# The first half of the event layer's output product as Strassen products among the fillers of an attention

## The chip, the core and the metric

The kernel runs on one core of one Trainium2 chip. The metric is the device time of one launch in microseconds (us). An engine runs its own queue of instructions in the order of the program and waits on semaphores for the others: PE is TensorE (matmuls and transposes into the eight PSUM banks), DVE is VectorE, ACT is ScalarE, POOL is GpSimd, SP is the queue that starts most DMAs. All data are float32.

## The reference

Two blocks work on 512 tokens of width 1024. The first is an attention with a short convolution and a grouped mixture of experts. The second has an even layer, whose two branches are a matrix memory (`mlstm_branch`) and a sparse attention (`nsa_branch`), and an odd recurrent layer. The change concerns the even layer's output product:

```python
def even_layer(h, w_in, ..., w_out):
    proj = h @ w_in + b_in
    m_cols, n_cols = jnp.split(proj, [MLSTM_COLS], axis=-1)
    ya = mlstm_branch(m_cols, ...)          # 512 x 512
    yb = nsa_branch(n_cols, ...)            # 512 x 512, ends in a softmax attention
    return jnp.concatenate([ya, yb], axis=-1) @ w_out     # w_out 1024 x 1024

x = x + y                                   # then the odd layer's norm and products
```

Rows 0 to 511 of `w_out` multiply `ya`, which is there before the attention of `yb` begins. That half of the product, `ya @ w_out[0:512]`, is the "first half" of the title.

## The kernel before

Everything is written by hand, engine by engine. The helpers record all operations, so that the profile shows few lines: L482 is `mm` (every matmul), L485 `tr` (every transpose), L1441 `tt` (every two-tensor operation of DVE), L1452 `stt`, L1468 `copy`, L1525 `ttr` (adds the mask to a bank of scores and takes the row's lowest value), L2828 every activation of ACT, L3490 the load of a weight. A DVE operation waits for the one before it (`own`, L1416).

A float32 matmul of the program stands in the trace as two records of the same size, so x4 in a row is two matmuls.

**The stage around the change** is `stage_d`, whose last part is the attention of `yb`. PE runs it in `softmax_d` (L687), DVE in the loop of its own `stage_d` (L2517), both over the same list of 24 items, six for each of four pairs of heads. The first item of a pair (kind 0) is the attention over compressed keys, the other five are bands of the two other attentions. An item passes through a pipeline, one step after the other:

- step i: PE computes the scores (`score`) into two banks of a ring of three (5, 6, 7); DVE's `lows` takes each bank and so frees it; ACT takes the exponentials; POOL weighs them (`weigh_d`), or for kind 0 DVE does (`weigh`, L2500, signalled as `cp`);
- step i + 2: PE transposes the probabilities (`turn_probs`) into two banks (3, 4), from which DVE (`probs`) and ACT copy one each;
- step i + 3: PE multiplies by the values (`values`, bank 0).

In the first four steps DVE also finishes a gate (`silu_z`, L2475).

**The fillers.** Between these pieces PE runs pieces of the output product, in banks 1 and 2, so that it has work while DVE, ACT and POOL deal with the softmax. `softmax_slots` (L172) spreads a list of pieces over two slots a step: a quota for each step, and one more piece in each of the first `ahead` slots. `FILL_D` (L461) is that table for this attention, and DVE adds up the results in the same table's order. Before the change it holds, at 0.81 pieces a step and four ahead, the groups `e0` (the first half of the product: four token tiles by two column halves, two pieces each, a piece being two matmuls of 128x512) and then `e1` (part of the second half, one piece each). When a group is complete, DVE adds the bank to the running sum `H` (`h_add`, L1518, 128x512).

The products are written in the loop's order on each engine: on DVE a step is `lows`, then `weigh` where it is due, the even slot's additions, `silu_z`, `probs`, and the odd slot's additions; on PE `score`, the even slot's pieces, `turn_probs`, the odd slot's pieces, `values`.

**Weights.** `wring` has four places of 2 MB. During the attention the two halves of `w_out` (`e_o0`, `e_o1`) lie in places 0 and 2, `o_y0` of the next layer goes into place 1 and `o_x0` into place 3. The SP queue starts the last two as soon as `n_z`, the last product before the attention, is through (`load`, L3470).

Of the kernel before, what the change touches and what calls it, by code (L numbers as in the profile page):

```python
# [87 lines left out]
PLACE = {}  # L88
# [33 lines left out]
ROWS_HAD = {"C": 5, "D": 7, "E": 9}  # L122
# [64 lines left out]
def build(nc, T, out):  # L187
    with ExitStack() as ctx:
# [203 lines left out]

        def of_features(key, g):

            w = wslot[PLACE[key][0]].rearrange("p (i k g j n) -> p i k g j n", i=2, k=4, g=2, j=2)
            sumX = nbs[0].rearrange("p (k g n) -> p k g n", k=4, g=2)
            sumY = pj[:, 1, :].rearrange("p (k g n) -> p k g n", k=4, g=2)
            q = dict(B11=w[:, 0, :, :, 1], B12=w[:, 0, :, :, 0], B21=w[:, 1, :, :, 1], B22=w[:, 1, :, :, 0], T1=sumY, T2=sumX)
            q.update(T3=q["B12"], T4=q["B11"])
            return {n: x if g is None else x[:, :, g] for n, x in q.items()}  # L400
# [60 lines left out]
        FILL_D = softmax_slots([("e0", i, h) for i in range(4) for h in range(2)] + [("e1", i, h) for i in range(4) for h in range(2)],  # L461
                               lambda g: {"e0": 2, "e1": 1}[g[0]], 0.81, NIT + 3, 4)


        def tensor(pe):
# [628 lines left out]
            def stage_d():  # L1094
# [142 lines left out]

                def piece(g, p):
                    if g[0] == "e0":
                        _, i, h = g  # L1240
                        if p == 0 and i == 0:
                            weight(f"e_o{h}")
                        if p == 0 and h == 0:
                            evacuated(("y1T", i))
                        out_part(g, i, h, (2 * p, 2 * p + 1), p == 0, p == 1)
# [17 lines left out]
            def stage_e():  # L1263
# [108 lines left out]
                for p in range(1, 4):  # L1372
                    for n in range(11):
                        if (p, n) == (1, 0):
                            pe.wait_ge(S("suma"), 11)
# [37 lines left out]
        def vector(v):  # L1413
# [834 lines left out]
            def stage_d():  # L2248
# [224 lines left out]
                copy(kcd.rearrange("p (g n) -> p g n", g=2), f.ap[:, 0:64].rearrange("p (g n) -> p g n", g=2)[:, :, 0:31], f)  # L2473

# [36 lines left out]
                def piece(g, p):  # L2511
                    if g[0] == "e0":
                        if p == 1:
                            h_add(g[1], g[2], full(*g))
# [948 lines left out]
        def sync(sp):  # L3463
# [6 lines left out]
            def load(key):  # L3470
                s, n, was = PLACE[key]
                if key == "o_x0":
                    was = "n_z"
# [262 lines left out]
```

## Time and profile before

| what | value |
|---|---|
| median of 3 runs | 1633.63 us (1633.06 to 1633.78) |
| the profiled execution | 1634.06 us, of which the span from first to last instruction is 1632.0 us |
| busy: PE, DVE, ACT, POOL | 1620.8, 933.6, 391.8, 205.1 us (99%, 57%, 24%, 13%) |
| chain that ended last | PE 96%, DVE 2% |
| the attention in the span | about 1209 to 1323 us |

"Busy" is the time in which an instruction of the engine was under way. PE is the engine that is nearly always busy, and the chain of waits, followed back from the last instruction, is almost wholly PE's own queue. Times in the rows count from the start of the span; the 2 us outside it are launch and end.

### The profile page before, as it was taken

What the parts mean: (1) busy time and instruction counts of PE and PEld (TensorE: products, weight loads), DVE (VectorE), ACT (ScalarE), POOL (GpSimd) and SP (SyncE); (2) the same over time, 40 slices, a digit from 0 to 9 for tenths busy, and PEclk for the clock granted to TensorE, in tenths of its full rate; (3) what the DMA queues carried; (4) which work ended last, traced back from release to release, by engine and by line L of the source; (5) the groups of instructions that cost most, each with busy time, mean ns of one, the idle gap of its engine ahead of it and who ended that gap; (6) DMA issues with size and microseconds to landing.
All of it is one profiled execution on the core that took longest, in us unless ns stands there. A gap on an engine that the chain in (4) does not pass through costs nothing.

```text
span 1632.0 us, 21303 instructions
## 1 busy us (share of the span) xinstructions
PE 1620.8 (99%) x8341; PEld 1077.0 (66%) x8341; DVE 933.6 (57%) x1581; ACT 391.8 (24%) x702; POOL 205.1 (13%) x267
## 2 busy tenths in 40 slices
PE   9999999999999999999999999999999999999999
PEld 5888888886543334334343887588876668888864
DVE  3665736684522323223233875868656666888863
ACT  3113202001210000000000222340135444554630
POOL 2333310001000000000000110101215430000000
PEclk9999999999999999999999999999999999999999
DMA  7323113234899999999999212412420010311201
GB/s 291 123 71 117 52 52 139 100 159 176 305 407 428 426 427 425 426 427 426 427 428 421 100 65 103 142 65 78 162 111 1 1 65 13 147 61 67 89 2 51
DMA packets 28358, 309.25 MB, mean 189 GB/s; under 512 B 4507, under 2 KB 4795, under 8 KB 10464
## 3 DMA queue, kind: packets, MB, share of 16 engines
q1 hardware_dynamic: 21456, 288.70, 43.5%
q0 software_dynamic: 6800, 19.16, 3.5%
q8 instruction: 68, 1.11, 0.3%
q14 instruction: 34, 0.28, 0.1%
HBM read 307.11 MB, written 4.20 MB: 191 GB/s over the span
## 4 chain that ended last, share of the span: by engine, by line
PE 96%; DVE 2%; ACT 0%; POOL 0%; issue 0%; DVEq 0%; ACTq 0%
PE ps L482 91%; PE ps L485 5%; DVE arena L1441 1%; POOL small L3302 0%; ACT arena L2828 0%; DVE wring L1441 0%; DVE H L1441 0%; DVE arena L1452 0%; DVE small L1456 0%; ACT HT L2828 0%; DVE HT L1468 0%; POOL small L3300 0%; DVE small L1441 0%; DVEq L1418 0%; DVE small L1460 0%
## 5 line engine op out<-in xcount | busy, mean ns | idle before, releaser
L482 PE MATMUL ps<-arena 128*32 128x32 f32 (+9 forms) x2708 | 526.3, 377 | 2.9 <-DVE arena L1452 1.5
L482 PEld LDWEIGHTS ps<-arena 128*64 128x64 f32 (+3 forms) x2708 | 250.9, 152 | 212.4 <-issue 200.6
L482 PE MATMUL ps<-wring,arena 128*64 128x512 f32 (+3 forms) x1256 | 380.6, 528 | 0.5 <-ACT arena L2828 0.5
L1441 DVE TENSOR_TENSOR arena<-ps,arena 128x512 f32<-128x512 f32 (+2 forms) x237 | 156.1, 659 | 350.5 <-PE ps L482 194.1
L482 PE MATMUL ps<-wring 128*128 128x256 f32 x1104 | 249.0, 380 | 0.0
L482 PEld LDWEIGHTS ps<-wring 128*128 128x128 f32 x1104 | 207.9, 190 | 28.4 <-issue 0.8
L482 PEld LDWEIGHTS ps<-wring,arena 128*64 128x64 f32 (+1 forms) x1256 | 162.4, 155 | 91.3 <-issue 82.7
L2828 ACT ACTIVATE arena<-ps 128x512 f32<-128x512 f32 (+4 forms) x138 | 78.5, 569 | 586.4 <-PE ps L485 320.8
L482 PE MATMUL ps<-wring,HT 128*128 128x256 f32 (+1 forms) x704 | 217.2, 459 | 1.4 <-ACT HT L2828 1.4
L1441 DVE TENSOR_TENSOR H<-ps,H 128x512 f32<-128x512 f32 x182 | 125.9, 692 | 85.8 <-PE ps L482 82.8
L482 PEld LDWEIGHTS ps<-wring,HT 128*128 128x128 f32 x704 | 130.3, 190 | 64.5 <-issue 53.5
L482 PE MATMUL ps<-HT,wring 128*128 128x256 f32 (+2 forms) x672 | 171.4, 416 | 0.0
L482 PEld LDWEIGHTS ps<-HT,wring 128*128 128x128 f32 (+1 forms) x672 | 123.5, 188 | 40.3 <-issue 26.2
L2828 ACT ACTIVATE arena<-arena 128x512 f32<-128x512 f32 (+7 forms) x143 | 90.0, 630 | 194.7 <-DVE arena L1441 174.4
L1468 DVE COPY arena<-ps 128x512 f32<-128x512 f32 (+4 forms) x115 | 70.6, 614 | 91.5 <-PE ps L482 71.6
L482 PE MATMUL ps<-HT,arena 128*64 128x512 f32 (+1 forms) x336 | 117.6, 502 | 0.1
L1441 DVE TENSOR_TENSOR arena<-arena 128x512 f32<-128x512 f32 (+10 forms) x175 | 107.7, 615 | 13.7 <-ACT arena L2828 3.8
L485 PEld LDWEIGHTS ps<-con,arena 128*128 128x128 f32 (+2 forms) x713 | 84.4, 155 | 29.0 <-issue 19.5
L485 PE MATMUL ps<-con,arena 128*128 128x128 f32 (+2 forms) x713 | 94.5, 275 | 1.1 <-DVE HT L1468 0.7
L2828 ACT ACTIVATE arena<-arena,small 128x384 f32<-128x384 f32 (+3 forms) x124 | 66.5, 536 | 119.7 <-DVE small L1525 92.9
L482 PEld LDWEIGHTS ps<-HT,arena 128*64 128x64 f32 (+1 forms) x336 | 52.8, 160 | 57.8 <-issue 53.9
L482 PE MATMUL ps<-arena,wring 128*128 128x256 f32 x352 | 78.8, 379 | 0.0
(133 smaller groups left out, 1092.2 us busy)
## 6 DMA issues: line engine op xcount, KB each, us to landing
wring<-in_w SPq DMA_DIRECT2D x47, 2048.0 KB, 21.5
wring<-in_dense SPq DMA_DIRECT2D x38, 2048.0 KB, 8.5
arena<-in_w SPq DMA_DIRECT2D x35, 2048.0 KB, 20.3
HT<-in_w SPq DMA_DIRECT2D x12, 2048.0 KB, 18.5
arena<-in_rows POOLq DMA_DIRECT2D x29, 256.0 KB, 3.8
wring<-in_dense SPq DMA_DIRECT2D x2, 1024.0 KB, 5.1
H<-in_x SPq DMA_DIRECT2D x4, 512.0 KB, 6.5
arena<-in_relb POOLq DMA_DIRECT2D x8, 256.0 KB, 6.3
```

Of the source, the lines that this page charges most:

```text
L482: return nc.tensor.matmul(o, l, r, start=start, stop=stop, skip_group_check=True)
L485: return nc.tensor.transpose(o, i, ident[0:i.shape[0], 0:i.shape[0]])
L1441: done(nc.vector.tensor_tensor(o, a, b, op), tell)
L1468: done(nc.vector.tensor_copy(o, i), tell)
L2828: ins = nc.scalar.activation(o, i, fn, **k)
```

## The change

The groups `e0` become two groups of 14 pieces, one for each column half, by Strassen's scheme in Winograd's form: A (512 tokens by 512) and B (512 by 512) are cut into quarters of 256, seven products of quarters take the place of eight, and sums of quarters of A (S1 to S4) and of B (T1 to T4) go in. A product is two pieces (token tiles), a piece two matmuls of 128x256. Partial results stay in a PSUM bank and DVE adds each of them to all the quarters of `H` in which it counts. The eight sums of A's and B's quarters that need space lie in place 3 of `wring`; so `o_x0`, which is loaded there, has to wait for the last product (`fronts`). T1 and T3 overwrite quarters of the weight. The quota rises from 0.81 to 1.4 pieces a step, and two slots have one more instead of four.

```diff
-        FILL_D = softmax_slots([("e0", i, h) for i in range(4) for h in range(2)] + [("e1", i, h) for i in range(4) for h in range(2)],
-                               lambda g: {"e0": 2, "e1": 1}[g[0]], 0.81, NIT + 3, 4)
+        FILL_D = softmax_slots([("e0", h) for h in range(2)] + [("e1", i, h) for i in range(4) for h in range(2)],
+                               lambda g: {"e0": 14, "e1": 1}[g[0]], 1.4, NIT + 3, 2)
...
 SEVEN = (("a", "A11", "B11"), ("b", "S2", "T2"), ("a", "A12", "B21"), ("b", "S3", "T3"), ("c", "S1", "T1"),
          ("b", "A22", "T4"), ("c", "S4", "B22"))
...
+                def front_seventh(g, p):                                    # PE
+                    h, (n, s) = g[1], divmod(p, 2)
+                    bank, x, y = SEVEN[n]
+                    was = bank in [b for b, _, _ in SEVEN[:n]]
+                    last = bank not in [b for b, _, _ in SEVEN[n + 1:]]
+                    if not s:
+                        if not n:
+                            weight(f"e_o{h}")
+                            evacuated(("y1T", 0), ("y1T", 1))
+                        if x == "A22":
+                            evacuated(("y1T", 2), ("y1T", 3))
+                        if not was:
+                            fill((g, bank))
+                        if y in ("T2", "T1", "T4"):
+                            pe.wait_ge(S("sumw"), saw("sumw"))
+                        if x in ("S2", "S3"):
+                            pe.wait_ge(S("suma"), 8 + int(x[1]))
+                        if was:
+                            pe.wait_ge(S("took"), saw("took"))
+                    f, w = F[g, bank], of_front(h)
+                    for k in range(2):
+                        ins = mm(f.ap[:, 256 * s:256 * s + 256], w[x][:, k, 128 * s:128 * s + 128], w[y][:, k, :],
+                                 not was and not s and not k, last and k == 1)
...
+                for i in (0, 2):                                            # DVE, before the attention
+                    freed(("y1T", i))
+                fronts = [of_front(h) for h in range(2)]
+                w = fronts[0]
+                tt(w["S1"], w["A21"], w["A22"], ADD)
+                tt(w["S2"], w["S1"], w["A11"], SUB, "suma")
+                def front_t23(h):
+                    w, (s, n, _) = fronts[h], PLACE[f"e_o{h}"]
+                    v.wait_ge(S(f"w{s}"), 16 * n)
+                    tt(w["T3"], w["B22"], w["B12"], SUB)
+                    tt(w["T2"], w["T3"], w["B11"], ADD, "sumw")
+                front_t23(0)
+                def front_seventh(g, n):                                    # DVE, after product n
+                    h, f, w = g[1], F[g, SEVEN[n][0]], fronts[g[1]]
...
+                    if n == 0:
+                        add(1, 0)
+                        add(1, 1)
+                        add(0, 1, "took")
+                        tt(w["T1"], w["B22"], w["T2"], SUB, "sumw")
+                        tt(w["T4"], w["B21"], w["T2"], SUB, "sumw")
+                        if not h:
+                            tt(w["S3"], w["A11"], w["A21"], SUB)
+                            tt(w["S4"], w["A12"], w["S2"], SUB, "suma")
+                    elif n == 1:
+                        add(0, 1, "took")
+                    elif n == 2:
+                        add(0, 0, f)
+                    elif n == 5:
+                        add(1, 0, f)
+                    elif n == 6:
+                        add(0, 1, f)
+                    else:
+                        add(1, 1, "took")
+                        if n == 3 and not h:
+                            front_t23(1)
...
                 if key == "o_x0":
-                    was = "n_z"
+                    was = "fronts"
```

Every operation of DVE above works on 512 columns in 128 partitions. The table puts the two groups' 28 pieces into steps 0 to 18 and the `e1` groups into steps 19 to 24; before, `e0` ends in step 14 and `e1` stands in steps 16 to 24.

How the instructions move, as the built programs list them (`wring` holds weights and the new sums, `HT` is A, `con` and `arena` the rest, `ps` the banks; in brackets the semaphores that an instruction waits for, where `freeN` says that bank N has been read out and `fullN` that it is written).

PE, from the fillers after the first item's scores to the first transpose, before:

```order
L482 MATMUL ps1<-wring,HT 128x512 x2
L482 MATMUL ps7<-arena 128x512 [waits free5,free7]
L482 MATMUL ps5<-arena 128x512
L482 MATMUL ps2<-wring,HT 128x512 [waits free2,w2]
L482 MATMUL ps2<-wring,HT 128x512 x3
L482 MATMUL ps1<-wring,HT 128x512 [waits free1,free2]
L482 MATMUL ps1<-wring,HT 128x512
L482 MATMUL ps6<-arena 128x512 [waits free7,free6]
L482 MATMUL ps7<-arena 128x512
L482 MATMUL ps1<-wring,HT 128x512 x2
L485 MATMUL ps3<-con,arena 64x128 [waits cp,free3]
```

And now:

```order
L491 MATMUL ps1<-wring,HT 128x256 x2
L491 MATMUL ps2<-wring 128x256 [waits suma,sumw,free2]
L491 MATMUL ps2<-wring 128x256
L491 MATMUL ps7<-arena 128x512 [waits free5,free7]
L491 MATMUL ps5<-arena 128x512
L491 MATMUL ps2<-wring 128x256 x2
L491 MATMUL ps6<-arena 128x512 [waits free7,free6]
L491 MATMUL ps7<-arena 128x512
L491 MATMUL ps1<-wring,HT 128x256 [waits took]
L491 MATMUL ps1<-wring,HT 128x256
L494 MATMUL ps3<-con,arena 64x128 [waits cp,free3]
```

The scores of item 1 are `ps7` and `ps5`, those of item 2 `ps6` and `ps7`. Between them stood six matmuls of 512 columns; now two of 256 stand there.

DVE, from the copy of the compressed keys to the first item's scores, before:

```order
L1468 COPY arena<-ps5 128x62 [waits free4,full5]
L1441 TENSOR_TENSOR ps5<-ps5,con 128x124 [waits free5,full5]
L1456 TENSOR_REDUCE small<-ps5 128x4 [waits v]
L1441 TENSOR_TENSOR arena<-ps5,small 128x4x31 [waits v]
L1441 TENSOR_TENSOR ps6<-ps6,con 128x124 [waits free5,full6]
```

And now:

```order
L1499 COPY arena<-ps5 128x62 [waits free4,full5]
L1472 TENSOR_TENSOR wring<-HT 128x512 [waits free5,free3,free1]
L1472 TENSOR_TENSOR wring<-wring,HT 128x512 [waits v]
L1472 TENSOR_TENSOR wring<-wring 128x2x256 [waits suma,w0]
L1472 TENSOR_TENSOR wring<-wring 128x512 [waits v]
L1472 TENSOR_TENSOR ps5<-ps5,con 128x124 [waits sumw,full5]
```

Four sums (S1, S2, T3, T2) have come in ahead of the first scores.

DVE, from `silu_z` of step 0 to the weighing of item 0, before:

```order
L1452 SCALAR_TENSOR_TENSOR arena<-arena,pcl 128x512 [waits free6,zm]
L1441 TENSOR_TENSOR H<-ps1,H 128x512 [waits zg,full1]
L1525 ISA arena,small<-ps7,arena 128x512 [waits free1,full7]
L1525 ISA small 128x1
L1525 ISA arena,small<-ps5,arena 128x512 [waits free7,full5]
L1525 ISA small 128x1
L1456 TENSOR_REDUCE small<-arena 128x8 [waits free5,ce]
```

And now:

```order
L1483 SCALAR_TENSOR_TENSOR arena<-arena,pcl 128x512 [waits free6,zm]
L1472 TENSOR_TENSOR H<-ps1,H 128x2x256 [waits zg,seventh]
L1472 TENSOR_TENSOR H<-ps1,H 128x2x256 [waits v] x2
L1472 TENSOR_TENSOR wring<-wring 128x2x256 [waits took]
L1472 TENSOR_TENSOR wring<-wring 128x512 [waits sumw]
L1472 TENSOR_TENSOR wring<-HT 128x512 [waits sumw]
L1472 TENSOR_TENSOR wring<-HT,wring 128x512 [waits v]
L1556 ISA arena,small<-ps7,arena 128x512 [waits suma,full7]
L1556 ISA small 128x1
L1556 ISA arena,small<-ps5,arena 128x512 [waits free7,full5]
L1556 ISA small 128x1
L1487 TENSOR_REDUCE small<-arena 128x8 [waits free5,ce]
```

Where one addition stood ahead of the reading of bank 7, seven operations stand now.

## Rows read from the trace of the kernel before

**Rows 1.** Windows, six steps of the attention: length, then each engine's busy us (instructions).

```profile
1227.55:1254.32 26.77, 26.73 (x196) 16.52 (x195) 17.40 (x53) 14.60 (x40) 14.00 (x21) 1.00 0.01 2
```

**Rows 2.** Timeline of PE (start, length, instructions) at the attention's start.

```profile
1209.08 1.98 PE L482 MATMUL ps<-wring,HT 128*128 128x512 f32 x4
1211.00 1.08 PE L482 MATMUL ps<-arena 64*128 64x31 f32 x16
1212.01 1.98 PE L482 MATMUL ps<-wring,HT 128*128 128x512 f32 x4
...
1214.98 5.42 PE L482 MATMUL ps<-wring,HT 128*128 128x512 f32 x12
1220.33 1.13 PE L482 MATMUL ps<-arena 64*128 64x512 f32 x4
1221.39 1.98 PE L482 MATMUL ps<-wring,HT 128*128 128x512 f32 x4
1223.21 0.60 PE L485 MATMUL ps<-con,arena 128*64 128x128 f32 x4
1223.74 1.14 PE L482 MATMUL ps<-arena 64*128 64x384 f32 x8
...
1234.30 1.09 PE L485 MATMUL ps<-con,arena 128*128 128x128 f32 x8
```

**Rows 3.** Timeline of DVE in the same microseconds; in brackets the idle time ahead.

```profile
1209.63 0.22 DVE L1468 COPY arena<-ps 128x62 f32<-128x62 f32 x1
1212.11 0.29 DVE L1441 TENSOR_TENSOR ps<-ps,con 128x124 f32<-128x124 f32 x1 [2.25 <-PE ps L482]
...
1214.20 0.75 DVE L1452 SCALAR_TENSOR_TENSOR arena<-arena,pcl 128x512 f32<-128x512 f32 x1
1215.06 0.69 DVE L1441 TENSOR_TENSOR H<-ps,H 128x512 f32<-128x512 f32 x1
1215.90 0.69 DVE L1525 CUSTOM_DVE_ANT_0 arena<-ps,arena 128x512 f32<-128x512 f32 x1
...
1216.74 0.69 DVE L1525 CUSTOM_DVE_ANT_0 arena<-ps,arena 128x512 f32<-128x512 f32 x1
...
1217.55 0.41 DVE L1456 TENSOR_REDUCE small<-arena 128x8 f32<-128x248 f32 x1
...
1219.15 0.69 DVE L1441 TENSOR_TENSOR H<-ps,H 128x512 f32<-128x512 f32 x1
...
1225.03 0.56 DVE L1525 CUSTOM_DVE_ANT_0 arena<-ps,arena 128x384 f32<-128x384 f32 x1
...
1227.01 0.75 DVE L1452 SCALAR_TENSOR_TENSOR arena<-arena,pcl 128x512 f32<-128x512 f32 x1
```

**Rows 4.** Timeline of PE later: 256-column matmuls; the first row reads `o_x0`.

```profile
1346.74 3.62 PE L482 MATMUL ps<-HT,wring 128*128 128x256 f32 x16
...
1351.08 24.34 PE L482 MATMUL ps<-HT,wring 128*128 128x256 f32 x112
```

**Rows 5.** Timeline of DVE later: operations back to back, from PSUM, within SBUF.

```profile
1326.38 1.49 DVE L1441 TENSOR_TENSOR H<-ps,H 128x512 f32<-128x512 f32 x2 [2.24 <-PE ps L482]
...
1383.16 2.21 DVE L1441 TENSOR_TENSOR arena<-arena 128x512 f32<-128x512 f32 x3
```

**Rows 6.** Timelines of DVE and PE at the attention's steps 10 and 11.

```profile
1258.45 0.69 DVE L1468 COPY arena<-ps 128x512 f32<-128x512 f32 x1
...
1261.17 1.04 PE L485 MATMUL ps<-con,arena 128*128 128x128 f32 x8
```

**Rows 7.** Page part 6: the dense weights' loads, KB each, us to landing.

```profile
wring<-in_dense SPq DMA_DIRECT2D x38, 2048.0 KB, 8.5
```

**Rows 8.** Windows of PE near 410 us: length, busy, granted clock, DMA.

```profile
408.00:409.00 1.00, 1.00 (x12) 1.00 1.03 426
...
410.00:411.00 1.00, 1.00 (x3) 0.50 0.57 213
```

**Rows 9.** Timeline of PE in those microseconds.

```profile
409.09 5.38 PE L482 MATMUL ps<-arena,pTf 128*128 128x512 f32 x8
```

More of the change, by code:

```diff
@@ L121 @@
 TOOKM_X = 28
-ROWS_HAD = {"C": 5, "D": 7, "E": 9}
+ROWS_HAD = {"C": 5, "D": 7, "E": 11}
 SPOT = {("w_pg0", "a"): 4, ("w_pg0", "d"): 5, ("w_pg1", "a"): 0, ("w_pg1", "d"): 3, ("w_pg0", "b"): 1, ("w_pg1", "b"): 2,
@@ L391, in of_weight, with of_front @@
             return dict(B11=b11, B12=b12, B21=b21, B22=b22, T1=b11, T2=sumW, T3=b12, T4=sumW)
+        def of_front(h):
+            (a11, a21), (a12, a22) = [[HT[:, 2 * i:2 * i + 2, 256 * j:256 * j + 256] for j in range(2)] for i in range(2)]
+            w = wslot[PLACE[f"e_o{h}"][0]].rearrange("p (k n) -> p k n", k=8)
+            (b11, b12), (b21, b22) = [[w[:, 2 * i:2 * i + 2, 256 * j:256 * j + 256] for j in range(2)] for i in range(2)]
+            x = wring[:, 3, :].rearrange("p (x k n) -> p x k n", x=8, k=2)
+            return dict(A11=a11, A12=a12, A21=a21, A22=a22, B11=b11, B12=b12, B21=b21, B22=b22, T1=b11, T3=b12,
+                        T2=x[:, 4 + 2 * h], T4=x[:, 5 + 2 * h], **{f"S{n + 1}": x[:, n] for n in range(4)})
         def of_features(key, g):
@@ L1236, in out_part @@
                     return f
+                def front_seventh(g, p):
[21 more added lines that the diff above has]
+                                 not was and not s and not k, last and k == 1)
+                    if s:
+                        ins.then_inc(f.full if last else S("seventh"), 1)
+                        used["fronts"] = f
                 def piece(g, p):
                     if g[0] == "e0":
[L1240 to L1245, printed above, removed]
+                        front_seventh(g, p)
                     elif g[0] == "e1":
@@ L1374, in stage_e @@
                         if (p, n) == (1, 0):
-                            pe.wait_ge(S("suma"), 11)
+                            pe.wait_ge(S("suma"), 13)
                         group(p, n)
@@ L2473, in stage_d, with add @@
                 copy(kcd.rearrange("p (g n) -> p g n", g=2), f.ap[:, 0:64].rearrange("p (g n) -> p g n", g=2)[:, :, 0:31], f)
+                for i in (0, 2):
[12 more added lines that the diff above has]
+                    h, f, w = g[1], F[g, SEVEN[n][0]], fronts[g[1]]
+                    if n in (2, 5, 6):
+                        v.wait_ge(f.full, f.at)
+                    else:
+                        heard("seventh")
+                    x = f.ap.rearrange("p (s n) -> p s n", s=2)
+                    def add(i, j, tell="v"):
+                        o = H[:, 2 * i:2 * i + 2, h * 512 + 256 * j:h * 512 + 256 * j + 256]
+                        tt(o, x, o, ADD, tell)
+                    if n == 0:
[15 more added lines that the diff above has]
+                        add(0, 1, f)
+                    else:
+                        add(1, 1, "took")
+                        if n == 3 and not h:
+                            front_t23(1)
                 def silu_z(i):
@@ L2512, in piece @@
                     if g[0] == "e0":
-                        if p == 1:
-                            h_add(g[1], g[2], full(*g))
+                        if p % 2:
+                            front_seventh(g, p // 2)
                     else:
```

## The prediction

> **What bounds it now.** I read the windows first, then the timelines of PE and DVE side by side. Over six steps of this attention PE is busy 26.73 of 26.77 us [rows 1], and in the first steps each row of PE begins where the one before it ends [rows 2]. So PE bounds the kernel here: a matmul saved is time saved, a wait of PE is time lost. DVE is busy 17.40 of the same 26.77 us [rows 1]. That average says little, since what matters is when each bank is read. At the start DVE is idle 2.25 us [rows 3], until PE delivers the first scores at about 1212; then it has operations without a break while PE works through three filler pieces in a row (the row x12) before the scores of item 2 [rows 2]. Those fillers are the cover of DVE's first steps.
>
> **The matmuls.** Three pieces with their neighbour's start take 5.35 us and one piece 1.82 us [rows 2]: two pieces more cost 3.53, so 1.76 each, and a break in the stream costs about 0.06. A 256-column record takes 24.34 / 112 = 0.217 us [rows 4], and a new piece has four: 0.87, with a break 0.93. Before, 16 pieces stood in 14 runs: 13 x 1.82 + 5.35 = 29.0 us. Now 28 stand in 27: 28 x 0.87 + 27 x 0.06 = 26.0. The gross gain is 3.0 us. Without any cost of breaks in the new stream it would be 4.6; with 0.08 for a break, which a lone piece shows if a 512-column record is just two of 256, it would be 2.4.
>
> **DVE's operations.** Eight `h_add`s go; 18 additions to `H` and 12 sums come, 22 more operations. An addition from PSUM takes 1.49 / 2 = 0.745, one within SBUF 2.21 / 3 = 0.737 [rows 5]: I take 0.74 for both. The lower end is 0.69, the busy time of one alone [rows 3], the upper 0.84 from the start of an `h_add` to the next start [rows 3]. In all that is 16 us more on an engine with 9.4 us free in 26.8 [rows 1]; on average it fits, so place decides.
>
> **The walk through the start.** DVE ends the copy of the compressed keys at 1209.85 [rows 3], as before. Its four sums end at 1212.81. The six small operations on the first scores, 2.09 us [rows 3], end at 1214.90, `silu_z` (0.86 to the next start) at 1215.76. Then come the seven operations after product 0, to 1220.94, and only then `lows` of item 1, whose first half frees bank 7 after 0.69, at 1221.63.
>
> PE starts its first piece at 1209.08, the first scores at 1210.01, and ends the second piece at 1211.9. The third piece needs T2 of 1212.81: a wait of 0.9. The scores of item 1 then wait 0.1 for bank 5; with 1.06 us [rows 2] they end at 1214.90, the next piece at 1215.83. The scores of item 2 need bank 7: **a wait of 5.8 us**, to 1221.63, where they started at 1220.33 before [rows 2]. So the work that was cover, 5.35 us of fillers, is now 0.93, and what it covered has grown.
>
> PE goes on: scores 1.06, piece 0.93, at 1223.62. `cp` comes after the second half of `lows` and the weighing (0.84 + 0.81 + 1.60 by the starts of [rows 3]) at 1224.19: 0.6 of wait. The transposes (0.53) and a piece end at 1225.65. The scores of item 3 need bank 6: DVE adds (0.74), runs `silu_z` (0.86) and reads for 0.69, to 1226.48: 0.8 of wait.
>
> DVE is still behind, so I follow it alone: the rest of these `lows` to 1227.44, `silu_z` and the addition of product 2 to 1229.04, `lows` of item 3 (1.98 by [rows 3]) and `silu_z` to 1231.88, the copy of the first transposed probabilities to 1232.62, the like `lows` of item 4 to 1234.60, then the three operations after product 3 (an addition, T3, T2), 2.22 us, to 1236.82, and a copy, to 1237.56. The transposes of item 3 wait for that copy's bank. Before, they started at 1234.30 [rows 2]. PE, which waits 0.3 at the transposes before for the same reason, would be there about 0.9 earlier, so DVE sets this time. **The transposes come 3.26 us later than before**, and all waits up to there are in that number.
>
> What is left to do differs too. Before, 8 `e0` pieces remained, each a run of its own: 8 x 1.82 = 14.6 us. Now 19 remain: 19 x 0.93 = 17.7 us. That is 3.1 us more. Together the kernel is 6.4 us behind on the same remaining work.
>
> **The second burst.** In step 10 the first product of the other half brings five operations, 3.7 us, ahead of DVE's copy. That copy ended at 1259.14 and the transposes that need its bank started at 1261.17, 2.03 later [rows 6]. PE has 0.97 us more ahead of them (three pieces where one stood: 2.79 against 1.82). 3.70 - 2.03 - 0.97 = 0.7 us of wait; 0 if DVE arrives earlier, 1.7 if those pieces do not help. Elsewhere one or two additions a step go into 1.57 us of free time a step [rows 1], and I take 0.2 for small waits (0 to 1).
>
> **The load of `o_x0`.** It moves from the start of the attention to the end of the last product, in step 18 of 27 and so near 1300. The first matmul that reads it starts at 1346.74 [rows 4], and such a load lands in 8.5 us [rows 7]. It costs nothing. Behind it on SP's queue stands `o_x1`, whose place is free only after the attention, before as now. If it were late, PE would wait at that matmul.
>
> **The clock.** PE's granted clock was 1.00 through the attention [rows 1]. Near 410 us, after a stretch of very short matmuls, it fell to 0.50 [rows 8], 1.2 instead of 2.4 GHz, and eight 512-column records took 5.38 us [rows 9], where eight at 12 in 5.42 [rows 2] take 3.6: 1.8 lost. A wait of 5.8 us may bring such a fall. As PE waits for DVE 0.6, 0.8 and about 1.2 us afterwards, those 1.8 fit into waits that are there anyway, and I add 0 (up to 1.8).
>
> The Trainium skill, page "TensorE: Matmul & The Clock Gate", section "Part 1: The HAM clock gate (the 'warmup' mystery)", says that an idle array falls back to half its clock and returns after sustained work. By that rule the fall is certain rather than possible, and short broken work after it could keep the clock low; the sum would stay as it is for one fall and be that of the second rival below for a long one. No idle time as long stands in this trace.
>
> **The sum.** 3.26 + 3.1 + 0.7 + 0.2 = +7.3 us. Against the profiled execution, 1634.06, that is 1641.4; that execution was 0.43 over the median, and I give the time against the median 1633.63: **1640.9 us**. With the bounds: DVE's 16 new operations up to that copy at 0.69 give -0.8, at 0.84 +1.6; the breaks -1.2 to +0.4; the second burst and small waits -0.9 to +1.8; the clock up to +1.8. All low gives 1638.0, all high 1646.5, which is the likeliest case's own range.
>
> **The rivals.**
> - *The cover holds.* If DVE were through with bank 7 by the time PE asks for it, 1215.8, only the gross gain of 3.0 us would be left: 1630.6. For break-even, the waits to the third item's scores (0.9 + 0.1 + 5.8 + 0.6 + 0.8 = 8.2) must shrink to 3.0, through the 12 operations that stand in that path: each would have to cost 0.31 instead of 0.74. For it speaks DVE's idle time of 2.25 us at 1209.86 [rows 3], which takes up most of the first four; against it that a 124-column operation takes 0.29 [rows 3] and 512 columns 0.69. Chance 0.05.
> - *The clock stays low.* If it is half from 1221.6 until the waits end, about 1232.6, PE does 5.5 us of work in 11 us where the walk has 9.3 (11 less waits of 0.6, 0.8, 0.3). It is late by 3.8, less the 0.9 that it had to spare at item 3's transposes: 2.9 more, 1643.8. For it: the work there is broken by waits. Against it: after the fall near 410 us the clock was back within the eight records. Chance 0.15.
> - *The sums within SBUF are cheaper than that row.* Of the 16 operations 10 read SBUF alone; at half the price the item 3 transposes come 3.7 us earlier, and with the second burst gone the sum is +2.9: 1636.5, no difference that can be told. For it: they are short strides in few tiles. Against: the 0.737 of [rows 5], equal to that from PSUM. Chance 0.10.
> - The forecast has the remaining 0.70.
>
> **The numbers.** A measurement of this kernel can tell about 0.2%, 3.3 us: under 1630.4 is faster, above 1636.9 slower. The forecast's cases and the clock's are slower but for some 0.04 at their lower end; the cheap sums are nearly all "same", with 0.02 slower; the first rival lies on the edge of faster, 0.03 there and 0.02 same. So faster 0.03, same 0.14, slower 0.83. The range reaches from 1636.0, which leaves out the first rival and part of the third, to 1646.5, which takes in the low clock and nearly all the bounds.
>
> **What would show it.** In the changed profile: a wait of PE of 5 to 6 us on DVE, at the 128x512 scores about 12.7 us after the first filler piece, with DVE's three additions to `H` and four sums into `wring` in that time; two waits under 1 us beside it; the transposes of item 3 at about 1237.6; the rest of the attention ending about 7 us later than 1323; the load of `o_x0` near 1300 with no wait after it. I am wrong if PE's rows at the start join without a gap, if the DVE sums take much less than 0.7 us, or if most of the loss stands in steps after 5.

## The result and the profile after

The changed kernel takes **1641.61 us** in the median of 5 runs, the kernel before 1633.63 in its 5 runs beside them: a ratio of 1.0054, 95% interval 1.004 to 1.0068. It is slower by 8.0 us. The ratios here and below are of the undisturbed executions, which leaves out two of e5's eleven (4373.95 and 8898.39 us), and are not quotients of the medians. The profiled execution of the changed kernel has a span of 1639.8 us (before 1632.0).

To compare runs, I count the attention from the row of the 31x31 matmuls just ahead of it to the products just behind it: 1208.73 to 1323.33 before, 114.60 us; 1208.29 to 1331.04 now, 122.75. The difference of 8.15 us is as much as the whole loss. In this execution the stage begins 0.44 us earlier than in that of before, so times are given from that row on where two runs are compared.

PE at the attention's start, as in [rows 2]; in brackets the wait ahead of a row:

```profile
1208.29 0.42 PE L491 MATMUL ps<-con,arena 31*64 31x31 f32 x8
1208.64 1.13 PE L491 MATMUL ps<-wring,HT 128*128 128x256 f32 x4
...
1212.59 1.10 PE L491 MATMUL ps<-wring 128*128 128x256 f32 x4 [0.67 <-issue]
1213.68 1.13 PE L491 MATMUL ps<-arena 64*128 64x512 f32 x4
1214.74 1.13 PE L491 MATMUL ps<-wring 128*128 128x256 f32 x4
1221.58 2.08 PE L491 MATMUL ps<-arena 64*128 64x512 f32 x4 [5.71 <-DVE small L1556]
1223.59 2.07 PE L491 MATMUL ps<-wring,HT 128*128 128x256 f32 x4
1225.46 1.06 PE L494 MATMUL ps<-con,arena 128*64 128x128 f32 x4
...
1237.86 1.09 PE L494 MATMUL ps<-con,arena 128*128 128x128 f32 x8 [0.23 <-DVE arena L1499]
...
1265.15 1.09 PE L494 MATMUL ps<-con,arena 128*128 128x128 f32 x8 [0.98 <-DVE arena L1499]
...
1331.04 10.57 PE L491 MATMUL ps<-wring,HT 128*128 128x512 f32 x24
```

DVE in the same microseconds, as in [rows 3]:

```profile
1209.55 0.69 DVE L1472 TENSOR_TENSOR wring<-HT 128x512 f32<-128x512 f32 x1
1210.28 0.69 DVE L1472 TENSOR_TENSOR wring<-wring,HT 128x512 f32<-128x512 f32 x1
1211.08 1.42 DVE L1472 TENSOR_TENSOR wring<-wring 128x512 f32<-128x512 f32 x2
...
1215.55 2.14 DVE L1472 TENSOR_TENSOR H<-ps,H 128x512 f32<-128x512 f32 x3
1217.72 1.42 DVE L1472 TENSOR_TENSOR wring<-wring 128x512 f32<-128x512 f32 x2
1219.17 0.69 DVE L1472 TENSOR_TENSOR wring<-HT 128x512 f32<-128x512 f32 x1
1219.90 0.69 DVE L1472 TENSOR_TENSOR wring<-HT,wring 128x512 f32<-128x512 f32 x1
1220.74 0.69 DVE L1556 CUSTOM_DVE_ANT_0 arena<-ps,arena 128x512 f32<-128x512 f32 x1
...
1235.45 1.56 DVE L1472 TENSOR_TENSOR wring<-wring 128x512 f32<-128x512 f32 x2
1237.11 0.69 DVE L1499 COPY arena<-ps 128x512 f32<-128x512 f32 x1
```

The reader is to see one thing first: PE's 5.71 us ahead of item 2's scores end 0.15 us after the DVE row of 1220.74, which reads bank 7, and ahead of that row stand the seven operations of product 0, from 1215.55 to 1220.59, with gaps of at most 0.04 us. Where three pieces, 5.35 us, were the cover [rows 2], there is now one of about 1 us.

Windows of the changed kernel (length, then busy us of PE, of PEld, which is PE's loading of weights, of DVE, ACT and POOL, each with its instructions; PE's granted clock; the DMA's share and GB/s), the last one in the microseconds of [rows 1]:

```profile
1219.00:1220.00 1.00, 0.00 (x0) 0.00 (x0) 0.93 (x3) 0.00 (x0) 0.00 (x0) 1.00 0.00 0
...
1224.00:1225.00 1.00, 1.00 (x3) 0.76 (x3) 0.96 (x2) 0.00 (x0) 0.89 (x3) 0.50 0.00 0
...
1227.00:1228.00 1.00, 1.00 (x5) 0.54 (x6) 0.90 (x3) 0.91 (x4) 0.00 (x0) 1.00 0.00 0
```

```profile
1227.55:1254.32 26.77, 26.51 (x216) 19.32 (x215) 21.37 (x58) 15.57 (x42) 14.82 (x23) 1.00 0.00 1
```

DVE's busy time in these microseconds has grown from 17.40 to 21.37 us; the changed kernel is some 4 us behind in them, so they are not quite the same steps. PE had stood still since 1215.9. Its granted clock fell from 1.00 to 0.50 (2.4 to 1.2 GHz) after 1220 and was back at 1227. That is why the rows from 1221.58 on take twice their usual time and why no wait stands between them (shown by e2 below).

### The profile page after: what moved, and what is told of

It reads as the page before. It is cut to its first block, busy times and chain, and to the rows that moved or that the text cites. A ratio compares the mean times of both kernels' runs of the same rounds, so it can differ in the third digit from the quotient of the medians.

```text
span 1639.8 us, 21439 instructions
## 1 busy us (share of the span) xinstructions
PE 1619.3 (99%) x8389; PEld 1084.5 (66%) x8389; DVE 949.1 (58%) x1603; ACT 391.8 (24%) x702; POOL 205.8 (13%) x267
## 4 chain that ended last, share of the span: by engine, by line
PE 92%; DVE 4%; DMA 2%; ACT 1%; issue 0%; POOL 0%; DVEq 0%; SPq 0%; ACTq 0%
PE ps L491 87%; PE ps L494 5%; DMA wring<-in_w 2%; DVE arena L1472 2%; DVE wring L1472 1%; DVE H L1472 0%; ACT arena L2905 0%; POOL small L3379 0%; DMA H<-in_x 0%; DVE arena L1483 0%; DVE arena L1556 0%; DVE small L1487 0%; DVE HT L1499 0%; DVE arena L1499 0%; ACT HT L2905 0%
## 5 line engine op out<-in xcount | busy, mean ns | idle before, releaser
L491 PE MATMUL ps<-wring 128*128 128x256 f32 x1168 | 266.1, 381 | 0.7 <-issue 0.7
L491 PEld LDWEIGHTS ps<-wring 128*128 128x128 f32 x1168 | 218.7, 190 | 32.7 <-issue 4.1
L491 PE MATMUL ps<-wring,HT 128*128 128x256 f32 (+1 forms) x688 | 201.4, 444 | 1.6 <-ACT HT L2905 1.6
L1472 DVE TENSOR_TENSOR H<-ps,H 128x512 f32<-128x512 f32 x192 | 132.8, 692 | 88.1 <-PE ps L491 84.4
```

The source lines that it names most:

```text
L491: return nc.tensor.matmul(o, l, r, start=start, stop=stop, skip_group_check=True)
L1472: done(nc.vector.tensor_tensor(o, a, b, op), tell)
```

## The experiments

Each was timed beside the kernel before on the same chip, but not all on one (e1 to e4, e5 to e8, e9 to e11 and e12 had a chip each), so runs are compared with each other by their attention. "Transposes" is the start of item 3's transposes, counted like the attention from the 31x31 matmuls.

| run | median us | ratio to before, 95% interval | transposes | attention |
|---|---|---|---|---|
| before | | | 25.57 | 114.60 |
| the change | 1641.61 | 1.0054, 1.004 to 1.0068 | 29.57 | 122.75 |
| e1_late_burst | 1642.35 | 1.0049, 1.0036 to 1.0063 | 29.56 | 122.73 |
| e2_warm | 1641.57 | 1.0048, 1.0034 to 1.0062 | 29.56 | 122.73 |
| e3_no_sums | 1634.99 | 1.0005, 0.9996 to 1.0014 | 24.39 | 116.31 |
| e4_load_late | 1633.86 | 1.0000, 0.9991 to 1.0009 | 25.57 | 114.60 |
| e5_hybrid | 1633.01 | 0.9992, 0.9982 to 1.0002 | 25.57 | 113.68 |
| e6_spread | 1643.07 | 1.0051, 1.0037 to 1.0065 | 28.30 | 124.03 |
| e7_pool_sums | 1638.42 | 1.0024, 1.0015 to 1.0033 | 27.97 | 119.88 |
| e8_pool_late | 1640.22 | 1.0039, 1.0025 to 1.0052 | 30.03 | 121.93 |
| e9_split | 1637.50 | 1.0023, 1.0014 to 1.0032 | 26.28 | 118.18 |
| e10_spread_warm | 1641.37 | 1.0046, 1.0032 to 1.006 | 28.29 | 122.41 |
| e11_hybrid_dve | 1635.97 | 1.0011, 1.0002 to 1.002 | 25.56 | 115.76 |
| e12_hybrid_dve2 | 1636.48 | 1.0020, 1.0011 to 1.0029 | 25.57 | 116.20 |

**e1: the place of the burst.** Product 0's operations go behind DVE's reading of item 1's scores and the weighing.

```diff
-                    for g, p in FILL_D[2 * i]:
+                    for g, p in (FILL_D[1] if i == 1 else []) + FILL_D[2 * i]:
...
-                    for g, p in FILL_D[2 * i + 1]:
+                    for g, p in FILL_D[2 * i + 1] if i else []:
```

> DVE takes the seven operations after product 0 behind the reading of item 1's scores and the weighing of item 0, instead of ahead of them; nothing else changes. If DVE's total work up to item 3's transposes sets the time (the walk of the prediction), the wait of 5.7 us at item 2's scores falls under 1 us, but the same microseconds come back as waits of PE for the read-out of product 0 and for bank 6 (some 3.5 us each): 1641.6, within 1 us of the changed kernel. If the order at bank 7 alone is the cause, the wait goes and does not come back: about 1636.5, 5 us less.

```profile
1220.55 1.13 PE L491 MATMUL ps<-arena 64*128 64x512 f32 x4 [0.57 <-DVE small L1556]
1225.16 2.08 PE L491 MATMUL ps<-wring,HT 128*128 128x256 f32 x4 [3.48 <-DVE H L1472]
```

These are PE's rows of item 2's scores and of the piece behind them (the stage begins at 1212.41 here). The 5.71 us have become 0.57, and 3.48 stand at the next piece, which needs product 0's bank read out; at item 3's scores, where the forecast had as much again, it is 0.78. The transposes are where they were to 0.01 us. Which of PE's rows shows the wait doesn't matter there; DVE's work up to the copy does.

**e2: the clock at the start.** Six matmuls of 128x512 without use fill the wait ahead of item 2's scores.

```diff
+                    if i == 1:
+                        for k in range(6):
+                            mm(banks[0].ap, HT[:, k % 4, 0:128], HT[:, k % 4, 0:512])
```

> Six matmuls of 128x512 whose results nobody uses (bank 0, overwritten later) stand on PE ahead of item 2's scores, 5.2 us of work in the wait of 5.7 us. PE's clock should then stay at 1.00 instead of half for 6.5 us. If the loss at the low clock lies within waits for DVE that follow anyway, as the prediction has it, the time is that of the changed kernel less 0 to 0.4 us: 1641.2 to 1641.6. If the low clock costs by itself, PE gains the 2.7 us that 5.4 us at half clock lose: 1638.9.

```profile
1221.57 1.13 PE L491 MATMUL ps<-arena 64*128 64x512 f32 x4 [0.56 <-DVE small L1559]
...
1224.01 0.60 PE L494 MATMUL ps<-con,arena 128*64 128x128 f32 x4 [0.26 <-DVE arena L1475]
...
1226.44 1.14 PE L491 MATMUL ps<-arena 64*128 64x384 f32 x8 [0.96 <-DVE small L1559]
```

The granted clock stays at 1.00. The transposes and the attention's length do not move by more than 0.02 us, and the kinds of wait that the walk had there appear: 0.26 at the transposes that need `cp` (0.6 in the walk) and 0.96 at item 3's scores (0.8), besides the 0.56 left at item 2's. The half clock of the changed kernel cost nothing, as it only filled waits. Nor does the wait itself set the time: 5.31 us of matmuls in its place leave 0.56 of it and the same transposes.

**e3: no sums.** The twelve sums and the waits for them go; the additions stay.

```diff
-                tt(w["S1"], w["A21"], w["A22"], ADD)
-                tt(w["S2"], w["S1"], w["A11"], SUB, "suma")
...
-                front_t23(0)
...
-                        tt(w["T1"], w["B22"], w["T2"], SUB, "sumw")
-                        tt(w["T4"], w["B21"], w["T2"], SUB, "sumw")
```

> The 12 sums of quarters (S1 to S4, T1 to T4) are left out with the waits for them; the products multiply what lies in their places, and all 18 additions to H stay. If DVE's work is the cause, 7.4 us of it go ahead of item 3's transposes: the wait at item 2's scores shrinks from 5.7 to about 2 us, the clock stays at 1.00, PE reaches those transposes 6 us sooner and the second burst's wait of 1.0 goes: 1634.5, about 1 us over the kernel before. If the new products themselves (short matmuls, breaks, their banks) are the cause, the time stays over 1638.

PE's row of item 2's scores:

```profile
1216.82 1.98 PE L491 MATMUL ps<-arena 64*128 64x512 f32 x4 [2.21 <-DVE small L1552]
```

The wait at item 2's scores is 2.21 us, the transposes come 5.18 us earlier than with the sums, and 6.44 of the 8.15 us are gone. So the twelve sums cost most of it. What is left, 1.7 us of the attention, is not a cost at the start: the transposes come 1.18 earlier than before, and 2.9 are lost behind them, where more pieces are left to do. The ratio of the whole times, 1.0005, cannot tell it from before. One part of the forecast missed: the clock did fall, to 0.50 from 1217 to 1220. PE still waits 0.42 for ACT at 1224.03, behind its slow rows; no run here keeps the clock up in this kernel, so what that fall cost is open.

**e4: the load.** The kernel before, with `o_x0` loaded behind the last group of the first half, near where the change has it.

```diff
                 if key == "o_x0":
-                    was = "n_z"
+                    f = F["e0", 3, 1]
+                    sp.wait_ge(f.full, f.at)
...
```

> The kernel before, but the load of o_x0 starts only when the last group of the first half of the product is through, near 1280 instead of 1208. If the moved load costs nothing, as the prediction has it, the time is 1633.6 within 0.3 us. If its place in SP's queue or its landing matters, the next layer's first matmuls wait for it and the time is over 1635.

Attention 114.60 in both, ratio 1.0000: nothing, as expected. The load is started at 1280.0 here and at 1296.2 in the changed kernel, so those last 16 us are covered only by the changed kernel's own rows, which show no wait at its first reader (below).

**e6: the sums spread over DVE's later steps.** In the changed kernel S3, T1, T4 and S4 of the first half and T3, T2, T1, T4 of the other move to later places on DVE, one or two at a time.

```diff
                     if n == 0:
...
-                        tt(w["T1"], w["B22"], w["T2"], SUB, "sumw")
-                        tt(w["T4"], w["B21"], w["T2"], SUB, "sumw")
...
                     elif n == 5:
                         add(1, 0, f)
+                        if not h:
+                            front_t23(1)
```

> The changed kernel with all sums still on DVE, but of its sums only S1, S2, T3, T2 and S3 stand ahead of the copy that item 3's transposes wait for: T1 behind that copy, T4 and S4 with product 4, T3 and T2 of the other half with product 5, its T1 and T4 with products 1 and 2. Eleven of the new operations instead of 16 in that path. Theory (an operation costs only where it stands ahead of that copy): the wait of 5.7 us at item 2's scores falls to about 2.8 (three operations instead of seven), item 3's transposes come 3.5 us earlier than in the changed kernel, the wait of 1.0 in step 10 goes; in all 1637.2 +- 0.8. Rival (DVE's work counts wherever it stands): 1641 to 1642, with new waits at other places.

My theory fell, and the rival is nearer, though 1643.07 lies 1 us above its range too. The first wait shrank as expected, to 2.81 us, but the transposes gained 1.27 us instead of 3.5: PE now waited 2.11 at item 3's scores and 0.78 for T1. T3 and T2 of the other half then met PE in step 8:

```profile
1251.54 0.78 PE L494 MATMUL ps<-con,arena 128*64 128x128 f32 x4 [1.94 <-DVE arena L1499]
1252.12 1.92 PE L491 MATMUL ps<-wring 128*128 128x256 f32 x4
```

After those 1.94 us the clock fell to 0.50, from 1252 to 1255, and there DVE was not late: it waits 0.84 and 0.98 us for PE's rows (at 1254.07 and 1255.74).

**e10: the clock in step 8.** The run with the spread sums, with four matmuls in that wait.

```diff
+                    if i == 8:
+                        f, w = F[("e0", 0), "c"], of_front(0)
+                        for n in range(4):
+                            mm(f.ap[:, 0:256], w["S4"][:, n % 2, 0:128], w["B22"][:, n % 2, :], n % 2 == 0, False)
```

> The run with the spread sums, whose PE stood still 1.94 us ahead of step 8's transposes, after which the granted clock was 0.50 for some 3 us and PE did its work there 1.6 us later. Here PE repeats the first half of product 6 twice in that wait (four more matmuls of 128x256, 1.7 us; they overwrite a bank with the same values). Nothing else changes. Theory (a fall of the clock costs its full size where PE sets the time, and nothing where DVE does): the clock stays at 1.00 from 1251 to 1256 and the time is 1.2 to 1.8 us under that run, 1640.4 to 1641.2. Rival (the time between is DVE's, as at the attention's start): the same time, 1642 to 1642.6.

One thing in that text is not so: the repeats start the bank anew and so leave out product 4's share in it. The rows of the same place are

```profile
1249.63 1.99 PE L491 MATMUL ps<-wring 128*128 128x256 f32 x8
1251.64 0.63 PE L494 MATMUL ps<-con,arena 128*64 128x128 f32 x4
1252.11 1.03 PE L491 MATMUL ps<-wring 128*128 128x256 f32 x4
```

The clock stays at 1.00 there, and the attention is 1.62 us shorter than without them, which is the theory's size; the medians differ by 1.7, while the ratios, 1.0051 and 1.0046, overlap. In the same trace the clock also fell at the start, to 0.50 from 1220 to 1223, behind the wait of 2.81 us at item 2's scores, where the run without the matmuls has 1.00 after the like wait; the transposes stand at 28.29 and 28.30. So in these runs a fall was paid where PE set the time and free where DVE did. The Trainium skill, page "TensorE: Matmul & The Clock Gate", section "Part 1: The HAM clock gate (the 'warmup' mystery)", says that the gate follows how busy the array has lately been, and that the point at which it switches differs from run to run. The two traces agree: after the same 2.81 us of standing still the clock fell in one execution and not in the other.

**e7 and e8: the sums on POOL.** In e7 POOL does all twelve sums, eight of them before its first weighing, where it is idle; in e8 DVE also takes product 0's additions late, as in e1.

```diff
+            gsum(w["S1"], w["A21"], w["A22"], ADD)
+            gsum(w["S2"], w["S1"], w["A11"], SUB, "empty")
+            front_t23(0)
...
+            front_t14(0)
-            for it in ITEMS:
+            for n_, it in enumerate(ITEMS):
                 if it["kind"]:
                     weigh_d(it)
+                if n_ == 5:
+                    front_t23(1)
+                if n_ == 11:
+                    front_t14(1)
```

> The changed kernel with its twelve sums on POOL: S1, S2, T3, T2, S3, S4, T1, T4 before it weighs item 1, T3 and T2 of the other half after item 5's, T1 and T4 after item 11's. All is computed. Theory (it is DVE's time alone that the sums cost): the time of the run without sums, 1635.0 +- 1.0, with item 3's transposes near 1232.5, if a sum takes POOL about 0.75 us, as its weighing of 512 columns does. First rival: POOL takes 1.2 us or more for a sum with two inputs, T2 comes at about 1215, PE waits some 3 us for it ahead of item 1's scores, and the time is 1636 to 1638. Second rival: POOL and DVE slow each other, DVE's operations take a third longer while POOL's sums run, and the transposes come 1 to 3 us later than without sums.

> The run with the sums on POOL, and DVE takes product 0's three additions after the reading of item 1's scores instead of before (T1 and T4 follow the weighing of item 1). Theory (DVE's work up to item 3's transposes decides, not which of PE's waits shows it): the wait at item 2's scores goes, waits at item 3's scores come, the transposes stay where they are, and the time is that of the run with the sums on POOL within 0.6 us. Rival (the wait at item 2's scores is a loss by itself): 1.5 to 2.2 us under that run.

POOL's and PE's rows of e7:

```profile
1209.43 1.27 POOL L3510 TENSOR_TENSOR wring<-HT 128x512 f32<-128x512 f32 x1 [24.82 <-DVE HT L1501]
1210.78 1.27 POOL L3510 TENSOR_TENSOR wring<-wring,HT 128x512 f32<-128x512 f32 x1
1212.12 2.94 POOL L3510 TENSOR_TENSOR wring<-wring 128x512 f32<-128x512 f32 x2
```

```profile
1215.20 2.05 PE L493 MATMUL ps<-wring 128*128 128x256 f32 x4 [3.12 <-POOL wring L3510]
1217.18 2.08 PE L493 MATMUL ps<-arena 64*128 64x512 f32 x4
```

The first rival of e7 held: a sum takes POOL 1.27 us or more, T2 comes at 1215.06, PE waits 3.12, and its clock falls to 0.50 until 1220. DVE then waits 3.11 us for item 1's scores, so by these rows this fall is paid; no run keeps the clock up here. The time, 1638.42, is 0.4 over that rival's range and lies between the change and e3. For e8 neither the theory nor the rival came true: I expected e7's time within 0.6, the rival had 1.5 to 2.2 less, and it is 2.05 us longer in the attention: DVE waits 5.36 us for those scores, and product 0's three additions, which in e7 fill that wait (1214.04 to 1216.18), come behind it, with a wait of PE of 2.47 and a second fall of the clock. By these rows e1's rule, that the order does not matter, holds only while DVE has no idle time.

**e9: POOL and DVE side by side.** T3 and T2 of the first half stay on DVE; POOL does the other ten sums.

```diff
+                tt(w["T3"], w["B22"], w["B12"], SUB)                        # DVE
+                tt(w["T2"], w["T3"], w["B11"], ADD, "half")
...
+            gsum(w["S1"], w["A21"], w["A22"], ADD)                          # POOL
+            gsum(w["S2"], w["S1"], w["A11"], SUB, "empty")
```

> The changed kernel with T3 and T2 on DVE, as there, and the other ten sums on POOL: S1, S2, S3, S4, T1, T4 before it weighs item 1, the other half's T3 and T2 after item 5's, T1 and T4 after item 11's. All is computed. In the run with all sums on POOL one took 1.27 to 1.47 us and T2 came 3.1 us late for PE; here S2 (two sums of 1.27) and T2 (two on DVE, in its idle time before the first scores) come side by side, near 1212. Theory (what the sums cost is DVE's time beyond its idle time, and nothing else): the time of the run without sums, 1635.0 +- 0.8, a wait of 2 to 2.5 us at item 2's scores, item 3's transposes at 1232.4 to 1233.4. Rival (POOL's sums slow DVE, or PE waits for POOL at product 1 or 4): 1636 to 1638.5, with DVE's 512-column operations over 0.9 us at the start or a wait of PE on POOL over 1 us.

```profile
1209.97 3.20 DVE L1477 TENSOR_TENSOR wring<-wring 128x512 f32<-128x512 f32 x2
...
1216.23 2.14 DVE L1477 TENSOR_TENSOR H<-ps,H 128x512 f32<-128x512 f32 x3
```

```profile
1209.68 1.27 POOL L3521 TENSOR_TENSOR wring<-HT 128x512 f32<-128x512 f32 x1 [24.82 <-DVE HT L1504]
1211.03 1.60 POOL L3521 TENSOR_TENSOR wring<-wring,HT 128x512 f32<-128x512 f32 x1
```

The rival held. DVE's two sums take 3.20 us beside POOL's, where alone they take 1.42 (1211.08 in the profile after), and PE waits 0.98 for them. The transposes come at 26.28 instead of 24.39, and the attention is 1.87 us longer than without sums. In e7 the three additions from PSUM took 2.14 us while POOL summed, as they do alone. The Trainium skill, page "SBUF — State Buffer", section "Who interferes with whom", says that a DVE instruction with two inputs in SBUF contends with a GpSimd instruction that reads SBUF, and that one with at most one SBUF input, outside the 2-port modes, does not. The traces agree on both counts: 1.60 against 0.71 us for a sum, 2.14 against 2.14 for three additions.

**e5, e11, e12: a version with less of it.** One column half is plain, in the slots that before has up to step 4; the other is by Strassen, a whole product in each of the seven slots that follow. In e5 POOL does its eight sums, in e11 and e12 DVE, one or two a step; in e12 S2 stands two steps earlier, S3, T1, T4 and S4 one.

```diff
+        for n, (i, o) in enumerate(((0, 0), (0, 1), (1, 0), (1, 0), (1, 1), (2, 0), (3, 1), (4, 1))):
+            FILL_D[2 * i + o].append((("p0", n // 2), n % 2))
+        for n, (i, o) in enumerate(((6, 0), (7, 0), (8, 1), (9, 1), (11, 0), (12, 0), (13, 1))):
+            FILL_D[2 * i + o] += [(("e0", 0), 2 * n), (("e0", 0), 2 * n + 1)]
```

```diff
+                    if i == 4:
+                        tt(w["S1"], w["A21"], w["A22"], ADD)
+                        tt(w["S2"], w["S1"], w["A11"], SUB, "suma")         # e11: at i == 6
+                    if i == 5:
+                        tt(w["T3"], w["B22"], w["B12"], SUB)
+                        tt(w["T2"], w["T3"], w["B11"], ADD, "sumw")
```

> The first half's second column half is computed as before (8 plain pieces in the slots that before has in steps 0 to 4), and only the first column half by Strassen, one whole product in each of the seven slots that follow; its eight sums stand on POOL, which is idle until item 1 is weighed. Theory (what is lost in the changed kernel is lost in the first five steps, because DVE's work there decides; elsewhere a product costs what its matmuls cost): steps 0 to 4 as in the kernel before, item 3's transposes within 0.5 us of there; then 7 products of about 1.85 (8 records of 0.217 and a break) where 8 pieces of 1.82 stood: 1.6 less, about 1.5 under the kernel before (ratio 0.9985 to 0.9997). Rival (any additional work of DVE comes back as waits): nine additions where four were, and no gain, 0 to 2 us over the kernel before.

> The run with one column half plain and one by Strassen, its eight sums on DVE instead of POOL, one or two at the end of each of steps 4 to 10, where DVE has over 1 us to spare in a step. Theory (an operation of DVE costs nothing where nothing that PE asks for soon stands behind it): within 0.6 us of the run with those sums on POOL. Rival (DVE's amount of work counts wherever it stands): eight operations of 0.74 more, half or more of it in the time, 3 to 6 us over that run.

> The run with one column half by Strassen and its eight sums on DVE, in which PE stood still 2.44 us ahead of product 1 because S2 was computed only at the end of step 6. Here S2 stands at the end of step 4 behind S1, and S3, T1, T4 and S4 each one step earlier than there. Same number of operations. Theory (it was the place of S2, not the eight operations): no wait over 0.5 us, the attention from the matmul of 31x31 to the products after it 113.7 us as with the sums on POOL, 2 us under the run before; the time 1632.5 to 1633.7, at or a little under the kernel before. Rival (eight more operations of DVE cost by their number): the wait of about 2.4 us comes back at another place and the time stays at 1635 to 1636.

PE's row of a whole product in e5 and the waits of e11 and e12:

```profile
1238.93 1.99 PE L498 MATMUL ps<-wring,HT 128*128 128x256 f32 x8
1240.77 1.04 PE L501 MATMUL ps<-con,arena 128*128 128x128 f32 x8
```

```profile
1244.54 1.97 PE L498 MATMUL ps<-wring 128*128 128x256 f32 x8 [2.44 <-DVE wring L1485]
```

```profile
1250.08 0.62 PE L501 MATMUL ps<-con,arena 128*64 128x128 f32 x4 [2.54 <-DVE arena L1512]
```

e5's start is that of before to 0.01 us, a product costs 1.84 us where a piece cost 1.82 [rows 2], and its attention is 0.92 us shorter than before. The theory had 1.5; waits of 0.38 and 0.17 took some of it. In the whole time that gain can't be told from nothing: 0.9992, interval 0.9982 to 1.0002. With the sums on DVE it is gone. In e11 PE waits 2.44 for S2; in e12, where S2 comes early, 2.54 at a copy of DVE in step 8, and the attention stays 2.1 us (e11) and 2.5 us (e12) longer than e5's. My theory that these operations only stood in the wrong place fell. In e12 five of the eight sums, 3.6 us, stand ahead of that copy; in e5 the idle times of DVE there that could take them are 1.26 and 0.26 us. The 2.1 left over is what the wait grew by, from 0.38 to 2.54, though the six steps' average of [rows 1] shows 1.57 us free in each. Two placements were tried; that no other would fit is not shown.

## Why the forecast came out as it did

The forecast was 1640.9 us, the median 1641.61. The mechanism, that DVE's added work up to the copy for item 3's transposes sets the time at the start, is shown by e1, e2 and e3. Several sizes were off, and part of the nearness is luck, as two errors in the fillers' term cancel.

- *The wait at item 2's scores*: 5.8 forecast, 5.71 measured. The path behind it is DVE's, shown by e1. Counted from the 31x31 matmuls, though, both ends come later than in the walk, PE's by 0.5 us and DVE's by 0.4, so that the difference agrees better than its ends. T2's wait was 0.67 instead of 0.9 (its row names no releaser; T2 is written at 1212.50, 0.09 ahead of it, and in e3 there is no such wait). The 0.1 at bank 5 is not seen.
- *The next waits, 0.6 for `cp`, 0.8 at item 3's scores, 0.3 and 0.9 at transposes*: of these the changed kernel shows 0.23 of the last, because the clock fell and PE was late itself. e2, with the clock kept up, shows 0.26, 0.96, none and 0.53, and 0.62 for ACT, which the walk did not have.
- *The transposes, 3.26 later*: 4.00 later. This term was mis-sized. From the end of the copy of the compressed keys to the end of the copy that they wait for I had 27.71 us; the rows give 28.38 (1209.42 to 1237.80). The four sums before the first scores took 3.08 instead of 2.96, T3 and T2 of the other half, beside POOL's weighing, 1.66 to the next start instead of 1.48, and 0.18 of waiting for item 4's scores and 0.10 more in reading them had no price in the walk. The rest of the 0.67 is pauses of 0.1 or less between rows.
- *The remaining fillers, 3.1 more*: from the transposes to the end, e3, e7 and e9 without burst have 91.9 us, before 89.03: 2.9. That it came so near is luck. The 19 new pieces take 18.29 us in e3, 0.96 each from start to start instead of 0.93, where 8 old ones took 14.54: 3.75. The 21 rows of transposes between them take 18.14 instead of 18.97, which the forecast did not have.
- *The second burst, 0.7*: 0.98 (1265.15). *Small waits, 0.2*: 0.3 is what these terms leave of the 8.15, not a measurement of its own. The three measured terms are 4.00 + 2.9 + 0.98 = 7.9, against 7.1 forecast.
- *The load, 0*: e4. It was started at 1296.2 and landed in 8.8 us, and its first reader, at 1354.45, joins the row before it.
- *The clock, 0*: e2. The fall came, and late DVE took it up; e10 shows what one costs without that. The rule that the prediction cites from the Trainium skill, page "TensorE: Matmul & The Clock Gate", section "Part 1: The HAM clock gate (the 'warmup' mystery)", that an idle array falls to half its clock, agrees with the trace after: 1.00 while PE stood still from 1215.9, 0.50 from 1221.
- *The rivals*: that the cover holds and that the sums are cheap both fall to the rows (5.71 us; 0.71 us a sum). That the clock stays low does not hold either: PE was at half clock until 1227 and late DVE took it up.
- *The gross gain, 3.0*: by e3's 0.96 a piece it is 29.0 less 27.0, so 2.0, and it is nowhere to be seen as such. Even without sums (e3) the attention is 1.7 longer than before; e5, where DVE's part of the bill is least, gets 0.9 of it back.
- *The sign of being wrong*: the prediction called itself wrong if most of the loss stood in steps after 5. From the transposes of step 5 on it is 4.15 of 8.15 us, so by the letter that happened. The sign did not fit the prediction's own sum, which had 3.1 + 0.7 + 0.2 = 4.0 of 7.3 there; most of that part is matmuls left to do, and not waits.

## What to carry to other kernels

A filler is cover as well as work: when fewer matmuls stand ahead of a wait, count what the other engine does in that time before counting the matmuls saved. Compare the extra operations with the engine's free time in the steps where they stand, not with an average over six steps, and follow that engine alone to the next place where PE needs it. A moved operation is free only if its new place, its consumer and the engine beside it all have room: each way tried here to move these sums (e6, e7, e9, e11, e12) was paid for somewhere else.

## What the runs showed of the hardware

- Two sums within SBUF took DVE 1.42 us alone, 1.56 to 1.80 beside POOL's weighing (1.80 in e6) and 3.20 beside POOL's sums; of POOL's own sums beside them in e9, the first took 1.27, the second 1.60.
- The granted clock fell to 0.50 where PE had stood still for 1.94 us (e6), 2.21 (e3), 2.47 and 3.09 (e8), 2.81 (e10), 3.12 (e7), 3.48 (e1) and 5.71 (the change). It stayed at 1.00 over 2.11 and 2.81 (e6), 2.44 (e11), 2.54 (e12) and 2.81 (e9). So among these stand-stills of 1.94 to 2.81 us the length alone does not tell a fall; the 2.81 of e6 and of e10 come after the same instructions.
- A fall cost nothing where DVE was late anyway (e2 against the change) and 1.6 us where PE set the time (e6 against e10).
